# One trunk layer on eight cores: four modulation loads at once, early input norm, one-pass modulation and keys, pooling moved to the last head

**Profile.** The page is one execution under the profiler, slowest core; times in us unless marked ns, Lnnn a source line. Parts: engine busy times, 40 slices in busy tenths (PEclk is TensorE's granted clock), DMA queues, the critical chain, the costliest instruction groups (busy, mean ns, idle before and its releaser), DMA issues.

```text
span 775.0 us, 11750 instructions; the slowest of 8 cores (759.1 to 775.0 us)
## 1 busy us (share of the span) xinstructions
PE 645.5 (83%) x3856; PEld 355.9 (46%) x3920; DVE 282.0 (36%) x469; ACT 252.5 (33%) x415; POOL 131.7 (17%) x169
## 2 busy tenths in 40 slices
PE   0043899979788396699999976999999999999995
PEld 0021445635455254255555443555555555444465
DVE  0005452474755753054344354412121212111433
ACT  0146752553545334212222456311111111112021
POOL 0000450855656442000000000000000000000000
PEclk9999999987767567699999988999999999999998
DMA  8894451730537777569344105466555342000203
GB/s 168 225 190 77 118 117 27 122 50 1 90 55 142 124 163 154 143 143 244 70 75 74 36 0 99 64 107 111 96 93 93 67 74 43 1 1 1 109 25 139
DMA packets 25514, 72.33 MB, mean 93 GB/s; under 512 B 3056, under 2 KB 12016, under 8 KB 21488
## 3 DMA queue, kind: packets, MB, share of 16 engines
q0 software_dynamic: 6912, 44.57, 34.1%
q1 hardware_dynamic: 18544, 27.01, 11.8%
HBM read 108.27 MB, written 7.86 MB: 150 GB/s over the span
## 4 chain that ended last, share of the span: by engine, by line
PE 75%; ACT 6%; DVE 6%; issue 5%; DMA 5%; SPq 3%; DVEq 0%; ACTq 0%; POOLq 0%
PE ps L467 42%; PE ps L662 12%; PE ps L638 5%; PE ps L517 4%; PE ps L647 4%; SPq L1110 3%; DMA pstr<-poolM 2%; ACT hT L716 2%; DVE ntmp L870 2%; PE ps L556 2%; DMA ring<-w_ada 1%; PE ps L554 1%; PE ps L613 1%; PE ps L481 1%; PE ps L505 1%
## 5 line engine op out<-in xcount | busy, mean ns | idle before, releaser
L467 PE MATMUL ps<-hT,ring 128*128 128x512 bf16 (+1 forms) x1784 | 347.0, 353 | 8.9 <-ACT hT L716 5.0
L467 PEld LDWEIGHTS ps<-hT,ring 128*128 128x128 bf16 x1824 | 182.1, 100 | 166.6 <-issue 38.1
L996 DVE TENSOR_TENSOR actT<-ps,silt 128x512 bf16<-128x512 f32 (+1 forms) x66 | 39.7, 602 | 146.9 <-PE ps L467 138.6
L830 ACT ACTIVATE silt<-ps 128x512 f32<-128x512 f32 (+1 forms) x66 | 34.6, 526 | 143.4 <-PE ps L467 142.9
L662 PE MATMUL ps<-actT,fow 128*128 128x512 bf16 (+1 forms) x390 | 71.7, 343 | 0.3
L989 DVE SCALAR_TENSOR_TENSOR xT<-ps,modT,xT 128x512 f32<-128x512 f32 (+1 forms) x48 | 31.3, 660 | 97.3 <-PE ps L662 72.9
L697 ACT ACTIVATE sqb<-xT 128x512 bf16<-128x512 f32 (+1 forms) x48 | 25.9, 555 | 110.1 <-DVE xT L989 75.6
L481 PE MATMUL ps<-scT,ring 128*128 128x2 bf16 x384 | 11.9, 165 | 53.3 <-ACT scT L672 38.5
L662 PEld LDWEIGHTS ps<-actT,fow 128*128 128x128 bf16 x396 | 38.7, 98 | 32.9
L647 PE MATMUL ps<-mergedT,ring 128*128 128x512 bf16 (+1 forms) x190 | 39.8, 373 | 1.3 <-DVE mergedT L980 1.2
L517 PE MATMUL ps<-ring,hT 128*128 128x512 bf16 x159 | 39.8, 413 | 0.1
(11 more groups left out here) (116 smaller groups left out, 648.3 us busy)
## 6 DMA issues: line engine op xcount, KB each, us to landing
ring<-w_ada POOLq DMA_DIRECT2D x12, 1024.0 KB, 11.0
ring<-wffin POOLq DMA_DIRECT2D x11, 1024.0 KB, 10.4
xT<-x SPq DMA_DIRECT2D x8, 1024.0 KB, 17.1
ring<-w_mrg POOLq DMA_DIRECT2D x8, 768.0 KB, 12.4
fow<-wffout POOLq DMA_DIRECT2D x6, 704.0 KB, 14.0
y<-xT SPq DMA_DIRECT2D x8, 512.0 KB, 3.4
ring<-w_head POOLq DMA_DIRECT2D x4, 768.0 KB, 9.5
invb<-invc SPq DMA_DIRECT2D x4, 640.0 KB, 17.5
```

The source lines that it names most:

```text
L467: ins = pe.matmul(pt[:, 0:n], w[:, kc, :], hT[:, kc, t0:t0 + n], start=kc == 0, stop=kc == KC - 1)
L830: act.activation(silt[:, N[it] % 2, 0:n], ps_of(it, 0)[:, 0:n], AF.Silu, bias=0.0, scale=1.0).then_inc(a_ff, 1)
L996: dve.tensor_tensor(actT[:, j, t0:t0 + n], ps_of(it, 1)[:, 0:n], silt[:, N[it] % 2, 0:n], ALU.mult).then_inc(v_act, 1)
```

**Timings so far.**

| what | value |
|---|---|
| time, median of 3 executions | 771.94 us (770.26 to 772.06) |
| the profiled execution's own time | 776.61 us |
| its span on the slowest core (core 2) | 775.0 us |
| spans of the 8 cores | 759.1 to 775.0 us |
| PE busy, of the span | 645.5 us (83%) |
| DVE / ACT / POOL busy | 282.0 / 252.5 / 131.7 us |
| DMA share of the 16 engines, 0 to 20, 20 to 40, 40 to 60 us | 0.86, 0.90, 1.00 |
| PE busy in 60 to 80 us and 80 to 120 us | 6.64 and 38.38 us |
| PE busy and granted clock, 160 to 200 us | 35.12 us, 0.78 |
| the same, 200 to 240 us | 33.75 us, 0.71 |
| the same, 240 to 280 us | 23.69 us, 0.64 |
| the same, 280 to 320 us | 27.09 us, 0.67 |
| key product on POOL, L1049, 8 times | 3761 ns each |
| query product on DVE, L904, 8 times | 3126 ns each |

**Reference program.**

```python
mod = silu(c) @ w_ada + b_ada                      # 6 x D_MODEL values: 12 blocks of 512
h = rmsnorm(x, norm1_g) * (1.0 + scale1) + shift1  # needs blocks 0 to 3 of w_ada
zq, zf_fwd, zf_bwd, zi, zog, zpool, zga, zgb = split(h @ w_in)
# mixer A, 4 heads, two directions: f = lb + (1 - lb) * sigmoid(zf);  k = 1 - f
# per chunk: b = cumsum(log f);  keys k * exp(-b), queries q * exp(b);  S_new = decay * S + k^T v
o_a = norm(o_fwd + o_bwd) * norm_g * silu(zog)
# mixer B: pooled means of 4 channel groups minus self (a banded matrix product), then pool_w
merged = sigmoid(zga) * (o_a @ w_branch_a) + sigmoid(zgb) * (o_b @ w_branch_b)
x = x + gate1 * (merged @ w_out)                   # gate1: blocks 4 and 5
h2 = rmsnorm(x, norm2_g) * (1.0 + scale2) + shift2 # blocks 6 to 9
x = x + gate2 * ((silu(h2 @ w_g) * (h2 @ w_u)) @ w_ffn_out)   # gate2: blocks 10 and 11
y = rmsnorm(x, final_g)
```

**Patch.** All four first modulation blocks have slots of their own and are requested at once; the vector that they are multiplied with is loaded first, and token groups 1 and 2 of the input are requested when the third block has landed. A new item `xn` multiplies the input with its reciprocal root mean square, and `mod` then needs one instruction per block, even ones on ScalarE, odd ones on VectorE. `rstd` has a place for every token group. The keys are made in one pass on VectorE, with the factor 1 - lb put into the bias of the exponential. The last multiplication of the states on GpSimd is done in five small pieces. The evacuation of a head's output (`on`) becomes an item apart from `nm`. In `plan()`, `zp` comes three blocks to a head, `p1` and `p2` of the first two groups move from the step between heads 2 and 3 into head 3, and blocks 7 to 11 of the modulation come later, 10 and 11 among the merge items. Transposes and scores take their PSUM banks from the pair "u".

```diff
 def plan():
-    order += [("ada", 0), ("rms", 0, 0), ("ada", 1), ("ada", 2), ("rms", 0, 1), ("ada", 3), ("mod", 0, 0), ("rms", 0, 2),
-              ("mod", 0, 1), ("pf", 0, 0), ("mod", 0, 2), ("pf", 0, 1), ("pf", 0, 2), ("gl", 0)]
-    order += [("pq", 0, tg) for tg in range(3)]
+    order += [("ada", 0), ("rms", 0, 0), ("xn", 0), ("ada", 1), ("ada", 2), ("ada", 3), ("mod", 0, 0), ("rms", 0, 1), ("xn", 1),
+              ("mod", 0, 1), ("pf", 0, 0), ("pq", 0, 0), ("rms", 0, 2), ("xn", 2), ("pf", 0, 1), ("pq", 0, 1), ("mod", 0, 2),
+              ("pf", 0, 2), ("pq", 0, 2), ("gl", 0)]
...
-    fill1 = [zp[0:3], zp[6:8], p1[0] + [("ada", 7)]]
-    fill2 = [zp[3:6], zp[8:10] + [("pf", 3, 0)], p2[0] + p1[1] + [("ada", 8)] + p2[1]]
     for hh in range(3):
...
+        order += [("gs", nx, 0), ("gs", nx, 1), ("po", hh, 0), ("po", hh, 1), ("ge", nx, 0), ("po", hh, 2), ("nm", hh, 0)]
+        order += zp[3 * hh:3 * hh + 2] + [("ge", nx, 1), zp[3 * hh + 2], ("nm", hh, 1)]
...
+        order += [("tr", nx, 0, 0), ("tr", nx, 0, 1)] + [("sc", nx, tg, 0) for tg in range(3)]
+        order += [("tr", nx, 1, 0), ("tr", nx, 1, 1)] + [("sc", nx, tg, 1) for tg in range(3)]
+        order += [("on", hh, 0), ("nm", hh, 2)]
+    order += [zp[9], ("u", 3, 0, 0), ("u", 3, 0, 1), ("st", 3, 0), ("on", 2, 1), ("mg", 0, 0), ("u", 3, 1, 0), ("u", 3, 1, 1),
+              ("st", 3, 1), ("on", 2, 2)] + p1[0] + [("u", 3, 2, 0), ("u", 3, 2, 1), ("st", 3, 2)] + p2[0] + p1[1]
+    order += [("mg", 0, 1)] + p2[1] + [("ada", 7), ("mg", 0, 2), ("ada", 8), ("end", 3), ("po", 3, 0), ("po", 3, 1), ("nm", 3, 0),
+                                      ("po", 3, 2), ("nm", 3, 1), ("on", 3, 0)] + p1[2]
...
-POOL_OF = {... "tr": "g", "sc": "g", ...}
+POOL_OF = {... "tr": "u", "sc": "u", ...}
...
         for b in range(4):
-            add_block(("ada", b), w_ada_d[b], b % 2)
+            add_block(("ada", b), w_ada_d[b], (0, 1, 3, 10)[b])
...
 # ScalarE
                 elif kind == "mod":
+                        for kc in range(0, KC, 2):
+                            act.activation(hT[:, kc, t0:t0 + n], xn[:, kc, t0:t0 + n], AF.Identity,
+                                           bias=modT[:, kc, g:g + 1], scale=G1[:, kc, g:g + 1]).then_inc(a_h, 1)
...
-                    act.activation(LFt[:, dr, 8:8 + T], BBt[:, dr, :], AF.Exp, bias=0.0,
+                    act.activation(LFt[:, dr, 8:8 + T], BBt[:, dr, :], AF.Exp, bias=lnom[:, dr * 4 + hh:dr * 4 + hh + 1],
...
 # VectorE
+                        for kc in range(1, KC, 2):
+                            dve.tensor_scalar(hT[:, kc, t0:t0 + n], xn[:, kc, t0:t0 + n], G1[:, kc, g:g + 1],
+                                              modT[:, kc, g:g + 1], ALU.mult, ALU.add).then_inc(v_h, 1)
...
+                elif kind == "xn":
+                    for hf in range(2):
+                        k4 = slice(4 * hf, 4 * hf + 4)
+                        dve.tensor_tensor(xn[:, k4, t0:t0 + n], xT[:, k4, t0:t0 + n],
+                                          rstd[:, t0:t0 + n].unsqueeze(1).broadcast_to([128, 4, n]), ALU.mult).then_inc(v_nt, 1)
...
+                    dve.scalar_tensor_tensor(kT[:, dr, :], SGt[:, dr, :], 1.0, LFt[:, dr, 8:8 + T], ALU.subtract, ALU.mult,
+                                             reverse0=True).then_inc(v_kd, 1)
...
 # GpSimd
-            load_block(0)
-            load_block(1)
+            for b in range(4):
+                load_block(b)
...
-                        pool.tensor_scalar(kT[:, dr, :], SGt[:, dr, :], nomlb[:, li:li + 1], omlb[:, li:li + 1],
-                                           ALU.mult, ALU.add).then_inc(p_kk, 1)
...
-                    pool.tensor_tensor(kT[:, dr, :], kT[:, dr, :], LFt[:, dr, 8:8 + T], ALU.mult).then_inc(p_kd, 1)
...
 # SyncE
+            sp.dma_start(out=cT[:], in_=cT_d).then_inc(d_c, 16)
             x_load(0)
...
+            sp.wait_ge(d_w[wslot[3]], 16)
             x_load(1)
             x_load(2)
```

More of the change, by code:

```diff
@@ L121, in plan @@
     p2 = [[("p2", g, tg) for tg in range(3)] for g in range(4)]
-    fill1 = [zp[0:3], zp[6:8], p1[0] + [("ada", 7)]]
-    fill2 = [zp[3:6], zp[8:10] + [("pf", 3, 0)], p2[0] + p1[1] + [("ada", 8)] + p2[1]]
     for hh in range(3):
         nx = hh + 1
[L126 to L129, removed]
+        on = [[("on", hh - 1, tg)] if hh >= 1 else [] for tg in range(3)]
@@ new lines, in plan @@
+        order += [("u", hh, 0, 0), ("u", hh, 0, 1), ("st", hh, 0)] + on[1] + [("pf", nx, 0)]
+        if hh == 2:
+            order.append(("ada", 5))
+        order += [("u", hh, 1, 0), ("u", hh, 1, 1), ("st", hh, 1)] + on[2] + [("pf", nx, 1)]
+        order += [("u", hh, 2, 0), ("u", hh, 2, 1), ("st", hh, 2), ("pf", nx, 2)]
+        order += [("gl", nx), ("end", hh)] + [("pq", nx, tg) for tg in range(3)]
+        order += [("gs", nx, 0), ("gs", nx, 1), ("po", hh, 0), ("po", hh, 1), ("ge", nx, 0), ("po", hh, 2), ("nm", hh, 0)]
@@ L335, in sem @@
             return stack.enter_context(nc.semaphore(name))
-        d_small, d_x = sem("d_small"), [sem("d_x%d" % i) for i in range(3)]
-        d_w = [sem("d_w%d" % i) for i in range(10)]
+        d_c, d_first, d_small, d_x = sem("d_c"), sem("d_first"), sem("d_small"), [sem("d_x%d" % i) for i in range(3)]
+        d_w = [sem("d_w%d" % i) for i in range(11)]
         d_pm, d_inv = sem("d_pm"), sem("d_inv")
@@ L343, in build_nc @@
         t_full, t_sq = sem("t_full"), sem("t_sq")
-        a_lb, a_sc, a_sq, a_rs, a_h, a_v, a_zp = [
-            sem("a_" + s) for s in ("lb", "sc", "sq", "rs", "h", "v", "zp")]
+        a_lb, a_lno, a_sc, a_sq, a_rs, a_h, a_v, a_zp = [
+            sem("a_" + s) for s in ("lb", "lno", "sc", "sq", "rs", "h", "v", "zp")]
         a_zog, a_q, a_sg, a_lf, a_cs, a_ex, a_kt = [
@@ L391, in build_nc @@
         wblocks, wb_of, wslot, wturn, wprev = [], {}, [], [], []
-        in_slot = [[] for _ in range(10)]
+        in_slot = [[] for _ in range(11)]
         def add_block(key, src, slot):
@@ L412, in build_nc @@
         add_block(("h", 3), w_head_d[3], 0)
-        for b in range(5, 12):
-            add_block(("ada", b), w_ada_d[b], 1 + b % 2)
+        for b in range(5, 8):
+            add_block(("ada", b), w_ada_d[b], 2)
+        add_block(("ada", 8), w_ada_d[8], 1)
+        add_block(("ada", 9), w_ada_d[9], 3)
         add_block(("m", 0), w_mrg_d[0], 0)
@@ L417, in build_nc @@
         add_block(("m", 2), w_mrg_d[2], 3)
-        late = [(("m", n_), w_mrg_d[n_]) for n_ in range(3, 8)] + [(("o", b), wout_d[b]) for b in range(2)]
+        late = [(("m", 3), w_mrg_d[3]), (("m", 4), w_mrg_d[4]), (("ada", 10), w_ada_d[10]), (("m", 5), w_mrg_d[5]),
+                (("m", 6), w_mrg_d[6]), (("ada", 11), w_ada_d[11]), (("m", 7), w_mrg_d[7])]
+        late += [(("o", b), wout_d[b]) for b in range(2)]
         late += [(("f", b), wffin_d[b]) for b in range(11)] + [(("fo", b), wffout_d[b]) for b in (6, 7)]
@@ L436, in build_nc @@
         NEXT_IN = {wprev[k]: k for k in range(len(wblocks)) if wprev[k] is not None}
-        LOAD_AFTER = {it: NEXT_IN[k] for k, it in ends.items() if k in NEXT_IN}
+        LOAD_AFTER = {it: NEXT_IN[k] for k, it in ends.items() if k in NEXT_IN and NEXT_IN[k] != wb_of[("ada", 9)]}
         def wtile(k, o, shp):
@@ L441, in wtile @@
             return slots[wslot[k]][:, o:o + n_el].rearrange("p (a b) -> p a b", a=shp[0])
-        small = [(cT, cT_d), (identb, idb_d), (badaT, b_adaT_d), (g1c, n1gT_d), (mfm, mf_d), (mbm, mb_d), (rmask, rmask_d),
-                 (g2c, n2gT_d), (fgc, fgT_d), (lb0, lb0T_d), (lb1, lb1T_d), (hng, hngT_d), (psc, pscT_d),
-                 (fneg, fneg_d), (s0t, s0_d)]
+        first = [(badaT, b_adaT_d), (g1c, n1gT_d), (lb0, lb0T_d), (lb1, lb1T_d)]
+        small = [(rmask, rmask_d), (identb, idb_d), (mfm, mf_d), (mbm, mb_d), (g2c, n2gT_d), (fgc, fgT_d), (hng, hngT_d),
+                 (psc, pscT_d), (fneg, fneg_d), (s0t, s0_d)]
         N_SMALL = 16 * (len(small) + 1)
@@ L712, in _ @@
                     t0, n, g = TGS[tg]
[L713 to L717, removed]
+                    act.wait_ge(v_mod, 4 if layer == 0 else 8)
+                    if layer == 0:
+                        act.wait_ge(v_G, 2)
+                        act.wait_ge(v_nt, 2 * tg + 2)
+                        for kc in range(0, KC, 2):
+                            act.activation(hT[:, kc, t0:t0 + n], xn[:, kc, t0:t0 + n], AF.Identity,
+                                           bias=modT[:, kc, g:g + 1], scale=G1[:, kc, g:g + 1]).then_inc(a_h, 1)
+                    else:
+                        for kc in range(KC):
+                            act.wait_ge(v_nt, 6 + 8 * tg + kc + 1)
+                            act.activation(hT[:, kc, t0:t0 + n], ntmp[:, kc % 2, 0:n], AF.Identity,
+                                           bias=modT[:, 24 + kc, g:g + 1], scale=1.0).then_inc(a_h, 1)
                 elif kind == "zp" or (kind == "v" and it[1] % 2 == 1):
@@ L731, in _ @@
                     t0, n, g = TGS[tg]
```

(66 more changed lines are left out.)

131 lines of the change are left out of this document (53 added, 78 removed).

**Effect.** Run time went up by 1.6%.

The changed kernel takes 785.33 us (median; the kernel before took 772.06 us beside it). The ratio is 1.0165, with a 95% interval of 1.015 to 1.018: slower by about 13 us, where 742 us were forecast. In some executions of the kernel before, two to four cores show a granted clock of 0.911 to 0.919 where the others show 0.93 to 0.94 and are some microseconds longer for it: cores 2 and 3 of the profiled one do, and so do five of the six that the last two experiments are held against (776.9 us in the middle; the one without it took 773.3 us).

A forecast was written before the change was run, and what follows sets the result against it. Two stages were taken to bound the start: full DMA up to 60 us, then block-by-block modulation through VectorE and ScalarE. The sum was 772 - 22 - 10 - 1 + 3 = 742 us, range 727 to 760.

The forecast's parts named there:

- The first modulation can start at about 40 us instead of 60.: Start: with four blocks, first token group and small tensors loaded, modulation can start at about 40 us, not 60.
- The sum of bytes: Start: four blocks (4 MB), first token group (2 MB) and small tensors (1.5 MB) make 36 us of full DMA.
- Head 0's weights and the second token group delay the first projection to about 51 us.: Start: these loads take another 11 us, putting the first projection at about 51 us.
- Modulation of a group falls from 13 us to 3 after a norm pass of some 4 us.: Start, VectorE and ScalarE: a group's modulation falls from 13 us to 3, after a norm pass of some 4 us.
- PE dense from about 60 us with the first projections behind it: 22 us gained.: Start: PE dense from about 60 us, first projections behind it, instead of gapless only from 86.39 us; 22 us gained.
- Moving pooling into head 3: Between heads 2 and 3: saves about half of PE's 10.7 us matrix wait and 10.2 us bank wait, 10 us.
- the keys 1 us: Heads: keys leave GpSimd (3.8 us a pass) for VectorE; PE waits little for them, so 1 us gained.
- thinner heads: Earlier heads: less filler for PE, so their decay chain may show, costing 3 us.
- the way to 778 us: Heads: less filler, PE stands, granted clock sinks, heads lose more than the start gains; about 778 us, slower chance 0.06.

The follow-up runs named there:

- the last two experiments: Changed kernel with input groups 1 and 2 issued early and squares one step earlier: 766.15 us; the same with modulation blocks 7, 8, 9 used early: 759.35 us.

**Why the prediction was wrong.**

The main cause of the slower kernel is the order in which the new item list takes the sums of squares of the input: restoring it, once the input is also requested early, makes the time 16 us shorter, where the whole loss is 13 us (782.2 to 766.2 us, on two chips where the kernel before took 771.1 and 773.3 us). The list puts the squares of token group 1 behind the modulation of group 0, and those of group 2 behind the projections and evacuations of group 0. The engines take their work in order, so each group's chain (squares, sum, squares, sum, reciprocal root, norm product, modulation) starts only when the chain of the group before has ended. With the squares one step earlier and the input requested ahead of the small tables, the time fell to 0.9867 of the kernel before, from 1.0165 (0.991 when held against the fastest execution of the kernel before on that chip, 773.3 us); with the early request alone it was 1.0143. The modulation of group 2 moved with the squares, ahead of the projections of group 1, and the two were not tried apart.

The claims, one by one:

- **"The first modulation can start at about 40 us instead of 60."** It started at 56.4 us. The sum of bytes was close, since group 0 landed at 40.3 us and the fourth block at 39.3. The failed step was to let modulation begin at the landing. Behind it lay a chain of 16 us: two passes of squares of 1.9 us, each with a sum of 1.9 us behind it, a table load of 1.3 us, the root 1.2 us, the norm product 4.5 us and the gains of the modulation. In the kernel before group 0 was there at 26.1 us, but its squares began only at 38.3 us, since the engines first waited for the last small table (landed at 34.7 us). The change removed that wait, and the four loads put the landing at 40.3 us in its place. The old squares ran, as did those of group 1, while blocks 2 and 3 were being loaded.
- **"Head 0's weights and the second token group delay the first projection to about 51 us."** It began at 71.5 us, the very time of the kernel before (71.4). Group 1, whose sums stood ahead of that projection in the list, was requested only at 44.0 us, behind small tables: one of 128 KB held the issue queue for 18.9 us while four weight blocks filled the DMA. The prediction had counted bytes and not the queue that requests them. Requested at 5.5 us instead, group 1 was there in time, yet the time went only to 782.2 us, since the order then held it. No run reached 51 us: with the order mended as well the first projection began at 68.8 us.
- **"Modulation of a group falls from 13 us to 3 after a norm pass of some 4 us."** The new sizes are right, 2.9 us and 4.5 us, but the 13 us are not in the trace. They seem to come from reading 1.7 us as the time of one column block; it is the time of two. The eight blocks of group 0 took 6.4 us on ScalarE, 7.2 us from the first product on VectorE. The old form and the new one with its norm pass (7.4 us) are about equally long, so this term had no gain to give where a group's chain is waited for.
- **"PE dense from about 60 us with the first projections behind it: 22 us gained."** The projections came in three pieces, at 71.5, 88.3 and 98.6 us, with the chains of groups 1 and 2 between them, and the start lost 10.4 us at the value projection. With the order mended it came to 9.6 us of gain (82.9 us against 92.5), still less than half.
- **Moving pooling into head 3 was to save 10 us, the keys 1 us, and thinner heads were to cost 3 us.** This part of the sum held. From the first state products of head 0 to the first merge product the changed kernel needs 181.8 us, where core 0 of the kernel before needs 192.4; as a mean over cores (of the kernel before without cores 2 and 3, whose mean clock was 0.92 and 0.91 in that profile) it is 181.5 instead of 188.6, so 7 us are saved where 8 were forecast. The waits of 10.7 us for a pooling matrix and of 10.2 us for a bank are gone, and PE's waits for keys fell from 4.1 to 2.3 us. The feared loss of clock in the heads, the way to 778 us, came in one place and was outweighed: against core 0 of the kernel before the granted clock is 0.79 instead of 0.87 at 160 to 200 us, but 0.83 instead of 0.63 at 240 to 280 and 0.84 instead of 0.73 at 280 to 320.
- **A cost in the heads that had no term is the PSUM banks.** Transposes and scores moved from three banks to the pair that state products and head norms use. PE waits 9.6 us at the transposes until ScalarE has read a norm's sum, and 9.0 us at the scores until a bank of transposes is emptied, 18.6 us in all; the same two waits were 0 and 2.6 us before. What the time would be with the old banks wasn't tried.
- **What had no term at all.** Modulation blocks 7 to 9 are used later in the new list, and they hold the slots into which merge blocks 1 and 2 are loaded. The merge stage, from the first merge product to the output projection, took 96.8 us instead of 88.1: a wait of 5.4 us, 2.9 us of slow matmuls after it, and 1.7 us for two modulation blocks that moved into the stage, less 1.2 us that the kernel before lost at the stage's end. The other cores of the changed kernel took 90.0 to 96.7 us for it. Giving merge block 2 another slot only moved the wait into the last head (786.0 us). With the squares early, using the three blocks early took 6.8 us off (766.2 to 759.4 us).
- **Head 0 also lost 5 us**, from the value projection to the first state products (50.3 us instead of 45.3). PE waits of 3.1 us stand against 1.4 us there, and the granted clock in the third output-gate projection was 0.73 instead of 1.00. Every variant has this loss (50.5 to 51.9 us). No run took it away. Waits of the scores for a bank of transposes are 2.3 us there against 0.3; that the gaps also cost the clock there is only argued.

The loads were not the cause in the way that the title of the change suggests: with the blocks through two slots again the kernel took 781.1 us (ratio 1.0134), as group 0 landed 8 us sooner and the fourth block 17 us later. Left open is what the earlier squares would do without the early request: group 1 lands at 63.7 us then, and the work on the fourth block would stand behind it on PE; it wasn't tried.

**What to carry to other kernels.**

When loads are moved forward, write down for each item what the in-order engines must have done before it, because data that has landed is worth nothing behind another group's work: norm squares of the next group belong ahead of the modulation of this one. Put bulk loads that the start needs ahead of small tables on an issue queue, and look at how long each issue holds the queue while the DMA is full. Count how many instructions one merged row of a timeline stands for before a time per instruction is taken from it. When the items of one kind move to other PSUM banks, look at who used those banks and how late they are read. An item that uses a weight block also frees its slot, so moving it later moves the next block's request; judge such a move by the request times, and try it together with the stage behind it.

**What the runs showed of the hardware.**

- An issue can hold SyncE's queue for a long time, and the size of its transfer doesn't decide which. In the changed kernel the issue of a 128 KB table took 18.86 us while four weight loads ran, where most others on the queue took 0.4 to 1 us. On all eight cores of every profile here it was the tenth issue of the program that was held: 13.7 us for a table of 4 KB in the kernel before, 18.1 us for the 128 KB table with two weight loads at a time, 32.2 us for half of group 2 of the input when that stood in its place (38.3 us for the four issues of groups 1 and 2 together). Why the tenth isn't shown. The next transfer on that queue is late by that time, whatever its size.
- With GpSimd's key passes gone, VectorE's query product (128x1280 from two f32 tensors in SBUF) took 1500 ns instead of 3126, with the same code and operands. The Trainium skill, GPSIMD Engine Reference, section Specifications, says that GpSimd's interfaces to SBUF are shared with VectorE, with contention for VectorE instructions that have two SBUF inputs; the product agrees. In the kernel before, the trace shows that the two engines took turns. The first key product of each head on GpSimd began inside a running sum of VectorE, which also has two inputs in SBUF, and ended 2.4 us after that sum; the query product began inside the key product and ended 1.35 us after it. So it was each time the later one that grew: the running sums took 2825 ns in both kernels, key products that began inside one 4.0 to 4.9 us and the others 2.6 to 3.0 us, and all eight query products 2.5 to 3.9 us.

```profile
157.07 2.83 DVE L896 TENSOR_TENSOR_SCAN BBt<-rmask,LFt 128x1280 f32<-128x1280 bf16 x1
157.46 4.86 POOL L1049 TENSOR_TENSOR kT<-kT,LFt 128x1280 bf16<-128x1280 bf16 x1 [1.57 <-ACT ein L770]
159.82 3.85 DVE L904 TENSOR_TENSOR qT<-q,BBt 128x1280 bf16<-128x1280 f32 x1
```
- One gap cost more than its length. After the wait of 5.4 us for merge weights, 16 matmuls took 6.51 us, 407 ns each, and the next 16 took 3.62 us, 226 ns each. The stretches of the trace (changed kernel; window, its length, busy time and instructions of PE, PEld, DVE, ACT and POOL, then granted clock, DMA share, GB/s) show the clock at 1.00 ahead of the gap, at 0.54 behind it, which is near the lower level of 1.2 GHz, and at 1.00 again after it:

```profile
335.00:343.80 8.80, 8.80 (x54) 4.61 (x50) 7.17 (x15) 0.00 (x0) 1.10 (x2) 1.00 0.82 200
343.80:349.20 5.40, 0.02 (x1) 0.00 (x0) 3.62 (x7) 0.00 (x0) 0.53 (x1) 0.92 0.98 190
349.20:355.60 6.40, 6.37 (x17) 2.32 (x18) 0.00 (x0) 0.60 (x1) 0.00 (x0) 0.54 1.04 192
355.60:365.00 9.40, 9.40 (x56) 5.37 (x55) 4.15 (x6) 2.56 (x5) 0.00 (x0) 1.00 0.99 285
```
